# Keys and values of the input projection in column form, and key columns loaded by the prompt attention

**Profiler page.** The page is one execution under the profiler, slowest core; times in us unless marked ns, Lnnn a source line. Parts: engine busy times, 40 slices in busy tenths (PEclk is TensorE's granted clock), DMA queues, the critical chain, the costliest instruction groups (busy, mean ns, idle before and its releaser), DMA issues. The chain is left out here.

```text
span 3877.9 us, 68987 instructions
## 1 busy us (share of the span) xinstructions
PE 3492.0 (90%) x29790; PEld 3160.8 (82%) x29790; DVE 1434.2 (37%) x1811; ACT 1013.2 (26%) x1408; POOL 476.6 (12%) x531
## 2 busy tenths in 40 slices
PE   5999999569964999869977989999999999999998
PEld 5999999248853777644334989999999999999997
DVE  3222221553245666325533223333333333233334
ACT  4111110433222665313421222121221221212112
POOL 1000000353422333400000000000000000000000
PEclk8999998569876999778988999999999999999999
DMA  5433321565515454342343332332332333333332
GB/s 162 118 109 110 108 82 42 162 195 130 137 43 196 174 205 152 110 136 44 73 134 119 87 76 88 88 98 88 88 98 88 98 88 90 96 88 97 89 88 99
DMA packets 506389, 423.90 MB, mean 109 GB/s; under 512 B 144613, under 2 KB 458454, under 8 KB 501518
## 3 DMA queue, kind: packets, MB, share of 16 engines
q1 hardware_dynamic: 481630, 302.76, 27.6%
q0 software_dynamic: 15392, 115.99, 8.2%
q10 hardware_dynamic: 9136, 1.72, 0.2%
HBM read 381.94 MB, written 65.76 MB: 115 GB/s over the span
## 5 line engine op out<-in xcount | busy, mean ns | idle before, releaser
L2724 DVE TENSOR_TENSOR f_w_lo<-wo_raw,f_w_hi 128x2048 fp32r<-128x2048 f32 x132 | 302.5, 2292 | 817.7 <-ACT f_w_hi L2696 817.7
L53 PE MATMUL d_ps<-hh,f_w_hi 128*128 128x260 f32 x2816 | 567.5, 283 | 12.4 <-DVE f_w_lo L2724 11.9
L57 PE MATMUL d_ps<-hh,f_w_lo 128*128 128x260 f32 x2816 | 568.0, 283 | 0.0
L55 PE MATMUL d_ps<-hl,f_w_hi 128*128 128x260 f32 x2816 | 567.1, 283 | 0.0
L2696 ACT CAST f_w_hi<-wo_raw 128x2048 fp32r<-128x2048 f32 x132 | 252.0, 1909 | 997.2 <-DMA wo_raw<-in_w_gate 394.4
L53 PEld LDWEIGHTS d_ps<-hh,f_w_hi 128*128 128x128 f32 x2816 | 434.8, 189 | 13.3 <-DVE f_w_lo L2724 12.6
L57 PEld LDWEIGHTS d_ps<-hh,f_w_lo 128*128 128x128 f32 x2816 | 434.6, 189 | 0.0
L55 PEld LDWEIGHTS d_ps<-hl,f_w_hi 128*128 128x128 f32 x2816 | 433.4, 188 | 0.0
L53 PE MATMUL d_ps<-f_hid_hi,f_w_hi 128*128 128x260 f32 x1408 | 283.8, 283 | 1.1 <-DVE xt L2748 1.0
L57 PE MATMUL d_ps<-f_hid_hi,f_w_lo 128*128 128x260 f32 x1408 | 283.4, 283 | 0.0
L55 PE MATMUL d_ps<-f_hid_lo,f_w_hi 128*128 128x260 f32 x1408 | 282.4, 282 | 0.0
(11 more groups left out here) (447 smaller groups left out, 5946.1 us busy)
## 6 DMA issues: line engine op xcount, KB each, us to landing
p_w<-in_w_in SPq DMA_DIRECT2D x46, 1024.0 KB, 5.6
wo_raw<-in_w_gate SPq DMA_DIRECT2D x44, 1024.0 KB, 5.7
wo_raw<-in_w_up SPq DMA_DIRECT2D x44, 1024.0 KB, 5.7
wo_raw<-in_w_down SPq DMA_DIRECT2D x44, 1024.0 KB, 5.1
wo_raw<-in_w_o SPq DMA_DIRECT2D x16, 1024.0 KB, 6.0
sel_d<-in_cache_slc_kv SPq DMA_DIRECT2D x364, 32.0 KB, 2.1
rk_chunks<-r_outb POOLq DMA_DIRECT2D x8, 1280.0 KB, 6.2
s_cur<-rk_chunks SPq DMA_DIRECT2D x8, 1280.0 KB, 7.5
```

Source lines behind the costliest of these rows:

```text
L53: pe.matmul(out[j], w_hi, x_hi[j], start=start, stop=False)
L55: pe.matmul(out[j], w_hi, x_lo[j], start=False, stop=False)
L57: last = pe.matmul(out[j], w_lo, x_hi[j], start=False, stop=stop)
L2724: dve.tensor_tensor(w_lo[:, s, :], w_raw[:, s, :], w_hi[:, s, :].bitcast(F32), ALU.subtract).then_inc(lo_done, 1)
```

**Old kernel.**

| | before |
|---|---|
| median of 3 executions | 3871.38 us (3859.22 to 3874.24) |
| profiled execution | 3879.54 us |
| its span | 3877.9 us |
| PE busy | 3492.0 us (90%) |
| DVE busy | 1434.2 us (37%) |
| ACT busy | 1013.2 us (26%) |
| POOL busy | 476.6 us (12%) |

**Task.**

```python
def nsa_heads(rest):
    q = rest[..., :D_NSA].reshape(B, T, N_KV, GQA, HEAD_DIM)
    kv = rest[..., D_NSA:D_NSA + 6 * KV_W].reshape(B, T, 3, 2, N_KV, HEAD_DIM)
    gates = jax.nn.sigmoid(rest[..., D_NSA + 6 * KV_W:])
    return q, kv[:, :, 0], kv[:, :, 1], kv[:, :, 2], gates
...
proj = xn @ lw['w_in']
xr = token_shift(proj[..., :R_COLS], ...)
rwkv_out, wkv_fin = rwkv7_mix(xr, ...)
q, cmp_kv, slc_kv, win_kv, gates = nsa_heads(proj[..., R_COLS:])
o_cmp, sel_idx, sel_ok = cmp_attend_select(q, compress(cmp_kv), ...)
o = gates[0] * o_cmp + gates[1] * slc_attend(q, sel_idx, slc_kv) + gates[2] * window(q, win_kv)
```

**Modification.** In the projection, the twelve key and value units take the column form too (two halves of 260 tokens, as do the eight query units now). Each finished unit is turned to rows by five transposes, one unit later, and the rows are copied and stored as before. The four units that hold the keys of the selected and the window branch are also stored as columns, into a new DRAM tensor `k_t`. Only the 48 gate columns stay in row form. Loops become straight-line code, and a weight slot is reloaded once its low part is made, not once its products are summed. The prompt attention loads the keys from `k_t`, into both halves of the partitions, and the values as rows; the 128 turning matmuls and their eight copies are gone.

```diff
 def stage_in_proj(nc, g):
...
+        def width(u):
+            return HALF if u < RU else HC
...
-                with sp.Fori(0, quads) as i:
-                    for s in range(4):
-
-                        sp.wait_ge(summed[s], i + 1)
-                        load(s, i * 512 + (4 + s) * P)
...
+                for u in range(UN + 1):
+                    s, n = u % 4, P if u < UN else 48
+                    if u >= 4:
+                        sp.wait_ge(lo_done, u - 3)
+                    sp.dma_start(w_raw[:, s, :, 0:n], w_view[:, :, u * P:u * P + n]).then_inc(loaded[s], 16)
...
-                def rows(chunk, b, units, n):
-                    pe.wait_ge(lo_done, units)
-                    for t, (r, m) in enumerate(ROW_TILES):
-
-                        pe.wait_ge(row_copied[t], chunk)
-                        for k in range(KT):
-                            last = three_products(pe, [ps[0:m, t, 0:n]], g.xh[:, k, r:r + m], g.xl[:, k, r:r + m],
-                                                  [w_hi[:, b, k, 0:n]], [w_lo[:, b, k, 0:n]], k == 0, k == KT - 1)
...
+                def turn(v):
+                    s = (CU + v) % 4
+                    wait_copied(pe, CU + v)
+                    if v:
+                        pe.wait_ge(row_copied, v)
+                    for t in range(4):
+                        pe.transpose(ps[:, 6, t * P:(t + 1) * P], ob[:, s, t * P:(t + 1) * P], g.ident[:])
+                    pe.transpose(ps[0:NB, 7, 0:P], ob[:, s, SEQ:TC], g.ident[:]).then_inc(turned, 1)
+
+                for u in range(UN):
+                    columns(u)
+                    if u > CU:
+                        turn(u - 1 - CU)
+                turn(KU - 1)
...
+                        pool.dma_start(g.k_t[r:r + P, :], ob[:, s, 0:SEQ]).then_inc(stored[s], 16)
...
 def stage_nsa_prompt(nc, g):
...
-                for t in range(NQ):
-                    sp.dma_start(kvr[:, t, :], g.kv_rows[t * P:(t + 1) * P, 512:1536]).then_inc(kv_in[t], 16)
                 for h in range(2):
                     sp.dma_start(kcT[half(h), :, :], g.kc_prompt.rearrange("(i d) c -> d i c", d=C)).then_inc(c_in, 16)
...
+                for br in range(2):
+                    for h in range(2):
+                        sp.dma_start(kT[half(h), :, br, :], g.k_t[br * 256:(br + 1) * 256].rearrange("(i d) t -> d i t", d=C)).then_inc(
+                            k_in, 16)
+                for br in range(2):
+                    sp.dma_start(vr[:, :, br, :], g.kv_rows[0:SEQ, 768 + 512 * br:1024 + 512 * br].rearrange(
+                        "(t p) n -> p t n", p=P)).then_inc(v_in, 16)
...
-                for n in range(8):
-                    i, br = n // 2, n % 2
-                    for t in range(NQ):
-                        if n == 0:
-                            pe.wait_ge(kv_in[t], 16)
-                        lo = br * 512 + i * C
-                        for h in range(2):
-                            last = pe.matmul(ps[half(h), n, t * P:(t + 1) * P], kvr[:, t, lo:lo + C], g.ident[:], start=True,
-                                             stop=True)
-                    last.then_inc(k_turned, 1)
...
                     if u == 0:
                         pe.wait_ge(cs_ready, NQ)
+                        pe.wait_ge(k_in, 64)
+                        pe.wait_ge(v_in, 32)
```

More of the change, by code:

```diff
@@ L238, in stage_in_proj @@
 def stage_in_proj(nc, g):
+    CU = KV0 // P
+    KU = 1536 // P
+    UN = CU + KU
+    RU = R_COLS // P
+    HC = TC // 2
     with ExitStack() as ctx:
-        w_raw = ctx.enter_context(nc.sbuf_tensor("p_w", [P, 2, KT, 256], F32))
-        w_hi = ctx.enter_context(nc.sbuf_tensor("p_w_hi", [P, 2, KT, 256], F32R))
-        w_lo = ctx.enter_context(nc.sbuf_tensor("p_w_lo", [P, 2, KT, 256], F32R))
+        w_raw = ctx.enter_context(nc.sbuf_tensor("p_w", [P, 4, KT, P], F32))
+        w_hi = ctx.enter_context(nc.sbuf_tensor("p_w_hi", [P, 4, KT, P], F32R))
+        w_lo = ctx.enter_context(nc.sbuf_tensor("p_w_lo", [P, 4, KT, P], F32R))
         ob = ctx.enter_context(nc.sbuf_tensor("p_ob", [P, 4, TA], F32))
@@ L248, in stage_in_proj @@
         ps = ctx.enter_context(nc.psum_tensor("p_ps", [P, 8, 512], F32))
[L249 to L255, removed]
@@ L256, in stage_in_proj @@
-        row_copied = [new_sem(nc, g, f"p_row_copied{i}") for i in range(5)]
-        row_stored = [new_sem(nc, g, f"p_row_stored{i}") for i in range(2)]
-        w_view = g.w_in.rearrange("(k p) n -> p k n", p=P)
[L259 to L267, removed]
-            s = u % 4
-            act.wait_ge(loaded[s], i * 16 + (u // 4 + 1) * 16)
-            act.copy(slot(w_hi, s, n), slot(w_raw, s, n)).then_inc(hi_done, 1)
@@ L273, in low, with sem @@
-        def low(dve, i, u, n=P):
+        def sem(name):
+            return new_sem(nc, g, "p_" + name)
+        loaded = [sem(f"w_in{s}") for s in range(4)]
+        stored = [sem(f"stored{s}") for s in range(4)]
+        row_stored = [sem(f"row_stored{b}") for b in range(2)]
+        hi_done, lo_done, summed, copied_d, copied_a = (sem(n) for n in ("hi_done", "lo_done", "summed", "copied_d", "copied_a"))
+        turned, row_copied, gate_summed, gate_copied = (sem(n) for n in ("turned", "row_copied", "gate_summed", "gate_copied"))
@@ new lines, in stage_in_proj, with key_row, in_columns, stores_of @@
+        w_view = g.w_in.rearrange("(k p) n -> p k n", p=P)
+        def width(u):
+            return HALF if u < RU else HC
+        def key_row(v):
+            return {4: 0, 5: P, 8: 2 * P, 9: 3 * P}.get(v)
+        def in_columns(u):
+            return u < CU or key_row(u - CU) is not None
+        def stores_of(s, u):
+            return 16 * sum(in_columns(n) for n in range(s, u, 4))
+        def wait_copied(eng, u):
+            eng.wait_ge(copied_a if u % 2 else copied_d, u // 2 + 1)
+        def high(act, u, n=P):
+            s = u % 4
+            act.wait_ge(loaded[s], 16 * (u // 4 + 1))
+            if u >= 4:
+                act.wait_ge(summed, u - 3)
+            act.copy(w_hi[:, s, :, 0:n], w_raw[:, s, :, 0:n]).then_inc(hi_done, 1)
@@ L274, in low, with copy_out @@
+        def low(dve, u, n=P):
             s = u % 4
-            dve.wait_ge(hi_done, i * 4 + u + 1)
-            dve.tensor_tensor(slot(w_lo, s, n), slot(w_raw, s, n), slot(w_hi, s, n).bitcast(F32),
+            dve.wait_ge(hi_done, u + 1)
+            dve.tensor_tensor(w_lo[:, s, :, 0:n], w_raw[:, s, :, 0:n], w_hi[:, s, :, 0:n].bitcast(F32),
                               ALU.subtract).then_inc(lo_done, 1)
+        def copy_out(eng, u, copy, done):
+            s, w = u % 4, width(u)
+            eng.wait_ge(summed, u + 1)
+            if u >= 4:
+                eng.wait_ge(stored[s], stores_of(s, u))
+                if u - 4 >= CU:
+                    eng.wait_ge(turned, u - 4 - CU + 1)
+            copy(ob[:, s, 0:2 * w].rearrange("p (h t) -> p h t", h=2),
+                 ps[:, 2 * (u % 3):2 * (u % 3) + 2, 0:w]).then_inc(done, 1)
@@ L279, in stage_in_proj, with copy_rows @@
+        def copy_rows(eng, v, copy):
+            b, c0 = (v // 2) % 2, (v % 2) * P
+            eng.wait_ge(turned, v + 1)
+            if v >= 4:
+                eng.wait_ge(row_stored[b], 32 * (v // 4))
+            copy(orow[:, b, 0:4, c0:c0 + P], ps[:, 6, :].rearrange("p (t n) -> p t n", t=4))
+            copy(orow[0:NB, b, 4, c0:c0 + P], ps[0:NB, 7, 0:P]).then_inc(row_copied, 1)
         with nc.Block() as block:
@@ L281, in _ @@
             def _(sp):
-                def load(s, col, n=P):
-                    sp.dma_start(slot(w_raw, s, n), w_view[:, :, bass.ds(col, n)]).then_inc(loaded[s], 16)
-                for s in range(4):
-                    load(s, s * P)
-                with sp.Fori(0, quads) as i:
-                    for s in range(4):
-                        sp.wait_ge(summed[s], i + 1)
-                        load(s, i * 512 + (4 + s) * P)
-                for s in range(2):
-                    sp.wait_ge(summed[s], quads + 1)
-                    load(s, (CU + 2 + s) * P)
@@ L316, in rows @@
-                def rows(chunk, b, units, n):
-                    pe.wait_ge(lo_done, units)
-                    for t, (r, m) in enumerate(ROW_TILES):
-                        pe.wait_ge(row_copied[t], chunk)
-                        for k in range(KT):
-                            last = three_products(pe, [ps[0:m, t, 0:n]], g.xh[:, k, r:r + m], g.xl[:, k, r:r + m],
-                                                  [w_hi[:, b, k, 0:n]], [w_lo[:, b, k, 0:n]], k == 0, k == KT - 1)
-                        last.then_inc(row_summed[t], 1)
@@ L326, in _ @@
[L326 to L337, removed]
@@ L339, in copy_columns, with columns @@
-            def copy_columns(eng, i, s, copy):
-                eng.wait_ge(summed[s], i + 1)
-                eng.wait_ge(stored[s], i * 16)
-                for h in range(2):
-                    copy(ob[:, s, h * HALF:(h + 1) * HALF], ps[:, 2 * s + h, 0:HALF]).then_inc(copied[s], 1)
```

(111 more changed lines are left out.)

**Forecast.** The prediction took TensorE to bound the projection and SyncE's gather to end the prompt attention. A gain of about 24 us less 3 us lost made -21 us, giving 3850 us with a range of 3838 to 3862 us.

**Effect.** New time over old: 0.9955, so close to no change.

The changed kernel takes 3849.7 us (median of 15 executions, 3841.76 to 3858.07) against 3863.66 us before (median of 15, 3859.22 to 3874.24). The ratio is 0.9955 with a 95% interval of 0.9946 to 0.9964: about 17 us less, 14 to 21 by the interval; the two medians lie 14 us apart. That is about the spread of either kernel's executions, 15 and 16 us, so the two profiled executions, 29 us apart, are not compared by their spans but stage by stage.

The account below looks back on a forecast made before the run.

Parts of the forecast that it names:

- The projection gains about 24 us: Projection: 1,152 key and value matmuls for 1,440 save 31 us, query units about 1 us; transposes cost about 7.5, bare turn 1.
- TensorE is not what ends the prompt attention; SyncE's gather is: Prompt attention: TensorE is done near 1996.4 us, SyncE's gather goes on to 2006.8 us, so nothing is gained here.
- TensorE could start some 15 us sooner there: Prompt attention: removed matmuls and earlier queries would let TensorE start some 15 us sooner, without setting the stage's end.
- The gather begins some 3 us later: Prompt attention, SyncE's queue: 5 MB ahead of the gather in place of 4 MB, in shorter rows; about 3 us lost.
- The sum is -21 us: Whole kernel: -24 us in the projection plus 3 us in the prompt attention, giving 3850 us.
- The likelier outcome: Whole kernel: faster by over 0.5%, chance 0.55, against 0.41 for within 0.5% and 0.04 for slower by over 0.5%.

**Why the prediction was right in its direction and wrong in some of its sizes.**

The main cause of the outcome is the number of matmuls in the projection. In row form a chunk of 256 key and value columns took 240 matmuls, of which 48 served a tile of only 8 sample tokens; in column form it takes 192. The projection's first matmul to its last start fell from 609.2 to 586.7 us. In the kernel before, with nothing changed but the 8-token tile summed over one slice in place of 16, the row phase alone ended 31 us earlier, 115 ns for each matmul left out, and the whole took 0.9936 of the time before (0.9918 to 0.9954). So straight-line code and early weight loads are not needed to explain the gain. The prompt attention gave 7.3 us of it back, in good part because its key loads each write only half of the partitions and hold up the transfers that end that stage.

The Trainium skill, in "TensorE: Matmul & The Clock Gate", section "Step-by-step: what each phase is for", says that a matmul's throughput is set by the columns that stream in. The trace agrees where 256 columns stream: starts lie about 118 ns apart against 128 tokens and about 116 ns apart against 8. It does not where few stream: the gate matmuls, with 48 columns against 128 tokens, start 112 ns apart at the same granted clock of 1.00.

- *The projection gains about 24 us.* Measured 22.5 us. A unit of 260 tokens ran at 11.52 us (ten of them from 375.75 to 490.95 us), 120 ns a matmul, as forecast, so the keys and values took 138.2 us in place of 169.8 us without their turns, 31.6 us less for the 31 us forecast. The turns (the transposes back to rows), with the bare last one, took 7.6 us for the 8.5 us forecast, and the eight query units saved 2.5 us for the 1 us forecast. The first 26 units, unchanged in form, took 2.8 us more, 1.0 us of it in the first unit, where the granted clock was lower (0.78 against 0.88 in the first 12 us), and the gates 1.2 us more; the forecast put both at nothing.
- *TensorE is not what ends the prompt attention; SyncE's gather is* (single transfers of the samples' selected cache rows, for the stage behind it). Right, and it held after the change: TensorE's last start moved from 323.2 to 319.6 us into the stage, while the stage grew from 334.8 to 342.0 us, because SyncE issued the last transfer of its gather that much later. The 128 turning matmuls that the change removed from this stage were worth nothing there.
- *TensorE could start some 15 us sooner there.* This missed, without weight in the sum: its first score matmul moved from 31.0 to 27.3 us into the stage. It follows the second query load, which landed 30.9 us into the stage before and 27.2 us after. SyncE issued both query loads within 3 us of the stage's start, but GpSimd's own loads of 6 MB go through the same 16 DMA engines in these 27 us.
- *The gather begins some 3 us later.* This is the step that failed, in size: it began 8.8 us later, 40.5 us into the stage in place of 31.7 us, and the stage lost 7.3 us. The gather waits for its row of addresses, which SyncE issues behind all loads and which landed 31.0 us into the stage before and 39.9 us after. The step counted the bytes, 5 MB for 4 MB, and named the shorter rows. What it left out is that the key loads each write 64 partitions. In a stretch of 6 us with those loads alone the busy engines moved 219 GB/s; with the same bytes and rows written to 128 partitions they moved 382 GB/s and the gather began 36.0 us into the stage. That accounts for 4.6 of the 8.8 us; the rest is not taken apart. With the old prompt attention put back on the new projection, it began at 32.9 us and the stage took 335.2 us.
- *The sum is -21 us.* The ratio says about -17 us (14 to 21). The forecast of 3850 us met the 3849.7 us closely by luck: it was subtracted from a median of three executions that was 8 us above the later one of fifteen, and the gain was set too high, by some 4 us against the ratio and 7 us against the medians. The likelier outcome, a gain of over 0.5% at a chance of 0.55, did not come: the gain was 0.45%, within the 0.5% that had 0.41.

The Trainium skill, in "SBUF — State Buffer", section "Door 1: The DMA port swizzle", says that a transfer's rate goes by the SBUF ports which its partitions reach, and that partitions 0 to 63 reach half of them, with a limit near 218 GB/s; the Trainium skill adds there, in section "Can I just issue two DMAs to hit both halves?", that two transfers, one on each half, follow one another and hardly add up. The trace agrees with both, at 219 GB/s with loads to the two halves queued together. An estimate from the limit of "SBUF — State Buffer" in the Trainium skill: 2 MB at 218 GB/s take 9.6 us, at twice the rate 4.8 us, a difference of 4.8 us, near the 4.6 us measured.

What stays open: when the row of addresses was put first on the queue, the gather began 14 us sooner into the stage, but its transfers were then issued more slowly, and the stage won 5.4 us only. The first seventeen took 19.52 us, 1.15 us each where 0.86 us is usual, and most of them were issued while loads were still moving; that this is the reason is not shown. The 2.9 us lost in the second batch are not explained, nor is the stage of the samples' picked rows behind it, 104.6 us after against 101.8 us before.

**What to carry to other kernels.**

Count matmuls with the rest tile in it: a tile of 8 rows costs nearly as much as one of 128 when the other operand streams the same 256 columns (116 against 118 ns a matmul here), so let the operand with the ragged edge stream. Before crediting the removal of work, look for the queue that ends the stage: here a chain of single transfers behind all the loads, so a change to those loads was priced by when that chain begins. And when a load is split over two halves of the partitions, price it at the rate of one half, not by its bytes.

**What the runs showed that was not expected.**

The 48 gate columns, left in row form, take about 41 us, more than three whole units of 128 columns at 11.5 us. The stretch of the changed kernel, with TensorE's granted clock as the third number from the end:

```profile
491.00:611.50 120.50, 120.50 (x1011) 120.28 (x1010) 27.12 (x24) 21.84 (x24) 7.31 (x12) 1.00 0.23 66
...
614.00:655.00 41.00, 40.89 (x241) 40.74 (x239) 0.00 (x0) 2.94 (x8) 1.43 (x3) 0.52 0.08 27
```

The engine is shown busy throughout, but its granted clock is 0.52 in the gates, mostly the lower of its two levels, after 1.00 in the units of 260 tokens right before; the first gate matmuls, still at the full clock, start 0.11 us apart though only 48 columns stream. At the lower clock they start 213 ns apart against 128 tokens and 40 ns apart against the 8 of the last tile, so here the pace goes by the tokens that stand in TensorE and not by the columns that stream. In column form the gates would be one more unit, and the 11.5 us of a unit against 41 us gives an estimate of what is there to be had, before the turn to rows; this was not tried.
